# Pair loop of a hybrid decoder step: the token mix of keys and values read from PSUM by halves, activation tables loaded ahead of waits

### Which function is being tuned?

```python
prev = concat([shift0[:, None, :], p[:, :-1]], axis=1)      # the token before
xs = p + (prev - p) * mu_shift                              # token mix
r, wl, k, v, al = split(xs)
w = -softplus(-(w0 + tanh(wl) @ w_decay2)) - 0.5
decay = exp(-exp(w))
a = sigmoid(a0 + al @ w_a2)
kk = k * k_k                                                # per head of 64
kk = kk * rsqrt(maximum(sum(kk * kk, -1), 1e-24))
k = k * (1 + (a - 1) * k_a)
S, o = wkv_scan(S0, r, decay, k, v, kk, a)                  # delta-rule state update
o = group_norm(o) + sum(r * k * r_k, -1) * v                # the bonus
```

### What was edited?

Keys and values: ScalarE now writes one copy, scaled by mu, in place of the plain one and the one scaled by 1 - mu. VectorE reads the projection from PSUM, scales it by 1 - mu and adds the copy read one column back, in two halves with a semaphore count each. The squares of the keys are issued before the scaled copy `kkq`, which has its own semaphore. Tiny activations of one column with Ln (after the gates) and with Sigmoid (before the last gram copy) are put in. The bonus product comes before gram W1 in VectorE's list.

```diff
+        q.memset(tV[:, SEQ:SS], 0.0)
...
         def lora(i):
...
-                pe.wait_ge(v_sb, 2 * i)
+                pe.wait_ge(v_mix, 2 * i)
...
         def values(i):                       # TensorE
...
-                pe.wait_ge(k_sb, 2 * i + h + 1)
+                pe.wait_ge(k_mix, 2 * i + h + 1)
...
         # ScalarE
+        def before(mu_t, mu, b, halves_done, ready):
+
+            halves_done(0)
+            a.activation(mu_t[:, 1:HT + 1], b[0][:, 0:HT], ACT.Copy, scale=mu).then_inc(ready, 1)
+            halves_done(1)
+            a.activation(mu_t[:, HT + 1:SEQ + 1], b[1][:, 0:SEQ - HT], ACT.Copy, scale=mu)
+            a.activation(mu_t[:, SS + 1:TS + 1], b[1][:, SEQ - HT:HT], ACT.Copy, scale=mu).then_inc(ready, 1)
+
+        def table_for(function):
+            act.drain()
+            a.activation(M.eps[:, 1:2], M.eps[:, 0:1], function)
...
         def keys(i):
             if i > 0:
-                act.wait_ge(k_mix, i)
-            shifted(pxk, tk, col("om_k", i), bank[0:2], lambda h: act.wait_ge(k_mm, 2 * i + h + 1), k_sb)
+                act.wait_ge(k_mix, 2 * i)
+            before(muk, col("mu_k", i), bank[0:2], lambda h: act.wait_ge(k_mm, 2 * i + h + 1), k_sb)
 
         def key_squares(i):
-            act.wait_ge(k_mix, i + 1)
+            act.wait_ge(k_mix, 2 * i + 2)
             if i > 0:
                 act.wait_ge(norm_mm, i)
                 act.wait_ge(bd_ok, i)
-            a.activation(kkq[:, :], ks[:, :], ACT.Copy, scale=col("k_k", i))
             a.activation(kk2[:, :], ks[:, :], ACT.Square, scale=col("k_k", i)).then_inc(kk_ok, 1)
+            a.activation(kkq[:, :], ks[:, :], ACT.Copy, scale=col("k_k", i)).then_inc(kkq_ok, 1)
...
         def values(i):                       # ScalarE
             if i > 0:
-                act.wait_ge(v_mix, i)
-            shifted(pxv, tv, col("om_v", i), bank[0:2],
+                act.wait_ge(v_mix, 2 * i)
+            before(muv, col("mu_v", i), bank[0:2],
                     lambda h: act.wait_ge(v_mm, i + 1) if h == 0 else used(act, M, N_KV(i)), v_sb)
...
             if i == 0:
                 latent_root()
+            elif more:
+                table_for(ACT.Ln)
             grams(g, "K0", "K1")
...
+            if i < NP - 1:
+                table_for(ACT.Sigmoid)
             grams(g, "O")
...
         # VectorE
+        def mixed(t, b, om, mu_t, h):
+
+            if h == 0:
+                return stt(t[:, 0:HT], b[0][:, 0:HT], om, mu_t[:, 0:HT], ALU.mult, ALU.add)
+            stt(t[:, HT:SEQ], b[1][:, 0:SEQ - HT], om, mu_t[:, HT:SEQ], ALU.mult, ALU.add)
+            return stt(t[:, SS:TS], b[1][:, SEQ - HT:HT], om, mu_t[:, SS:TS], ALU.mult, ALU.add)
+
         def mix_keys(i):
-            dve.wait_ge(k_sb, 2 * i + 2)
-            v.tensor_copy(pxk[:, SS:SS + 1], col("ss_k", i))
-            v.tensor_copy(M.shc[:, 8 + i, :], pxk[:, SEQ:T + 2:SS - SEQ + TD])
+            ts(muk[:, SS:SS + 1], col("ss_k", i), col("mu_k", i), None, ALU.mult)
             dr()
             if i > 0:
-                dve.wait_ge(kk_ok, i)
-            stt(ks[:, :], pxk[:, 0:TS], col("mu_k", i), tk[:, :], ALU.mult, ALU.add).then_inc(k_mix, 1)
+                dve.wait_ge(kkq_ok, i)
+            dve.wait_ge(k_sb, 2 * i + 1)
+            mixed(ks, bank[0:2], col("om_k", i), muk, 0).then_inc(k_mix, 1)
+            dve.wait_ge(k_sb, 2 * i + 2)
+            v.tensor_copy(M.shc[:, 8 + i, :], bank[1][:, SEQ - HT - 1:HT:TD])
+            mixed(ks, bank[0:2], col("om_k", i), muk, 1).then_inc(k_mix, 1)
...
         def mix_values(i):
...                                           # as mix_keys, into tV, from muv
...
-            grams(g, "W0", "W1")
+            grams(g, "W0")
             if more:
                 bonuses(i)
+            grams(g, "W1")
```

More of the change, by code:

```diff
@@ L389, in pairs @@
     lsq, rkv = M.xsq, M.rx
-    pxk, tk, ks, pxv, tv = sb("pxk", T + 2), sb("tk", TS), sb("ks", TS), sb("pxv", T + 2), sb("tv", TS)
+    muk, ks, muv = sb("muk", T + 2), sb("ks", TS), sb("muv", T + 2)
     pxr, tr, r, rkp = sb("pxr", 74), sb("tr", 73), sb("r", 73), sb("rkp", 73)
@@ L408, in pairs @@
         sem(n) for n in ("sa_sb", "k_sb", "k_mix", "L_ok", "ex_ok", "kk_ok", "kf_ok", "kk_max", "rooted", "bd_ok", "v_sb", "v_mix", "r_sb", "r_ok", "rk_ok", "bonus_ok"))
-    qa_ok = sem("qa_ok")
+    qa_ok, kkq_ok = sem("qa_ok"), sem("kkq_ok")
     gram_act, gram_dve, sp_at, sp_z, sp_br, sp_a, sp_w, sp_o, lat_out = (
@@ L492, in _ @@
             q.memset(t[:, TS:SS + C], 0.0)
+        q.memset(tV[:, SEQ:SS], 0.0)
         q.memset(rB[:, 1, TD:C], 0.0)
         q.memset(zI[:, NC, TD:C], 0.0)
-        for t in (pxl, pxk, pxv):
+        for t in (pxl, muk, muv):
             q.memset(t[:, 0:1], 0.0)
-        for t in (tl, tk, tv):
+        for t in (tl, ks):
             q.memset(t[:, SEQ:SS], 0.0)
@@ L623, in gram @@
             if job in ("S", "V0"):
-                pe.wait_ge(*((r_ok, g + 1) if job == "S" else (v_mix, g + 1)))
+                pe.wait_ge(*((r_ok, g + 1) if job == "S" else (v_mix, 2 * g + 2)))
             b = job_bank(M, g, job)
@@ L690, in _ @@
             if i == NP - 1:
-                pe.wait_ge(v_sb, 2 * NP)
+                pe.wait_ge(v_mix, 2 * NP)
         wide_tiles(pe, nc, M, N_ZA, hT[:, :, W0:T], bank[1:3], range(2))
@@ L913, in unscaled @@
         def unscaled(i):
-            dve.wait_ge(kk_ok, i + 1)
+            dve.wait_ge(kkq_ok, i + 1)
             stt(nb[:, :], kkq[:, :], -1.0, sa[:, 1, :], ALU.mult, ALU.mult)
@@ L939, in mix_values @@
         def mix_values(i):
-            dve.wait_ge(v_sb, 2 * i + 2)
-            v.tensor_copy(pxv[:, SS:SS + 1], col("ss_v", i))
-            v.tensor_copy(M.shc[:, 16 + i, :], pxv[:, SEQ:T + 2:SS - SEQ + TD])
+            ts(muv[:, SS:SS + 1], col("ss_v", i), col("mu_v", i), None, ALU.mult)
             dr()
@@ L945, in mix_values @@
                 dve.wait_ge(gram_mm, len(JOBS) * (i - 1) + JOBS.index("A0"))
-            stt(tV[:, 0:TS], pxv[:, 0:TS], col("mu_v", i), tv[:, :], ALU.mult, ALU.add).then_inc(v_mix, 1)
+            dve.wait_ge(v_sb, 2 * i + 1)
+            mixed(tV, bank[0:2], col("om_v", i), muv, 0).then_inc(v_mix, 1)
+            dve.wait_ge(v_sb, 2 * i + 2)
+            v.tensor_copy(M.shc[:, 16 + i, :], bank[1][:, SEQ - HT - 1:HT:TD])
+            mixed(tV, bank[0:2], col("om_v", i), muv, 1).then_inc(v_mix, 1)
         def mix_receptance(i):
```

### What does the profiler show before the change?

The page is one execution under the profiler, slowest core; times in us unless marked ns, Lnnn a source line. Parts: engine busy times, 40 slices in busy tenths (PEclk is TensorE's granted clock), DMA queues, the critical chain, the costliest instruction groups (busy, mean ns, idle before and its releaser), DMA issues.

```text
span 665.8 us, 18453 instructions; the slowest of 8 cores (642.2 to 665.8 us)
## 1 busy us (share of the span) xinstructions
PE 562.6 (84%) x7350; PEld 468.1 (70%) x7350; DVE 258.6 (39%) x618; ACT 244.2 (37%) x561; POOL 140.2 (21%) x246
## 2 busy tenths in 40 slices
PE   0799888989998888989678799989899897776887
PEld 0468667878777776878666799878744465765777
DVE  0542262544435373543203522534012275444432
ACT  3234436465665646365220211360017443112000
POOL 1000040000000488300148865000001000434200
PEclk9999998999999999999776678768689999899969
DMA  8999175576172444627895425135003640989640
GB/s 210 290 327 311 69 218 173 130 217 155 21 199 53 136 112 109 172 48 190 199 313 191 154 96 96 58 117 211 1 0 126 216 166 0 289 303 333 220 150 21
DMA packets 75044, 106.54 MB, mean 160 GB/s; under 512 B 57432, under 2 KB 58096, under 8 KB 66384
## 3 DMA queue, kind: packets, MB, share of 16 engines
q1 hardware_dynamic: 70816, 92.25, 45.4%
q0 software_dynamic: 2800, 10.85, 5.6%
q10 hardware_dynamic: 1344, 2.27, 1.3%
HBM read 90.25 MB, written 15.10 MB: 158 GB/s over the span
## 4 chain that ended last, share of the span: by engine, by line
PE 67%; issue 10%; DVE 7%; DMA 7%; ACT 5%; SPq 2%; DVEq 2%; ACTq 0%; POOLq 0%
PE bank L530 17%; PE bank L143 11%; PE bank L367 8%; DMA ring<-in_panels 4%; PE bank L1422 3%; PE bank L1383 3%; PE bank L1336 3%; PE bank L1406 2%; DMA hT<-in_x 2%; PE bank L1319 1%; PE bank L576 1%; PE bank L1337 1%; PE bank L246 1%; PE bank L1394 1%; PE bank L1442 1%
## 5 line engine op out<-in xcount | busy, mean ns | idle before, releaser
L530 PE MATMUL bank<-hT,ring 128*128 128x260 f32 x512 | 116.6, 385 | 4.6 <-ACT pa_sa L739 4.6
L530 PEld LDWEIGHTS bank<-hT,ring 128*128 128x128 f32 x512 | 96.2, 190 | 21.1 <-issue 6.6
L143 PE MATMUL bank<-hT,ring 128*64 128x72 f32 (+1 forms) x1376 | 58.5, 252 | 15.4 <-issue 9.2
L143 PEld LDWEIGHTS bank<-hT,ring 128*64 128x64 f32 x1376 | 54.4, 159 | 21.7 <-issue 21.0
L1071 POOL TENSOR_TENSOR prelude<-prelude,solver_tmp 128x31 f32<-128x31 f32 (+15 forms) x62 | 37.5, 604 | 9.5 <-POOL solver_tmp L1069 1.0
L1069 POOL TENSOR_TENSOR solver_tmp<-prelude 128x31 f32<-128x31 f32 (+15 forms) x62 | 34.2, 552 | 8.9
L1026 POOL DMA_DIRECT2D prelude<-rec_a x1 | 0.6, 592 | 119.0 <-DMA rec_b<-pa_kbT 119.0
L894 DVE TENSOR_TENSOR_SCAN pa_L<-pa_seg,pa_sa 128x521 f32<-128x521 f32 x8 | 10.5, 1314 | 38.0 <-ACT pa_sa L739 38.0
L1976 ACT COPY work<-bank 128x256 f32<-128x256 f32 x18 | 6.6, 372 | 46.9 <-PE bank L367 46.1
L1336 PE MATMUL bank<-work 128*128 128x128 f32 x128 | 22.8, 309 | 0.1
L2032 DVE SCALAR_TENSOR_TENSOR work<-bank,dec,work 128x64 f32<-128x64 f32 x72 | 14.9, 276 | 20.2 <-PE bank L367 17.0
(11 more groups left out here) (400 smaller groups left out, 1185.3 us busy)
## 6 DMA issues: line engine op xcount, KB each, us to landing
ring<-in_panels SPq DMA_DIRECT2D x57, 1024.0 KB, 8.0
cache<-in_panels SPq DMA_DIRECT2D x4, 1024.0 KB, 11.0
rec_z<-pa_zI SPq DMA_DIRECT2D x8, 288.0 KB, 5.9
rec_b<-pa_kbT SPq DMA_DIRECT2D x8, 288.0 KB
rec_v<-pa_akV SPq DMA_DIRECT2D x8, 288.0 KB, 5.2
rec_w<-pa_kVd SPq DMA_DIRECT2D x8, 288.0 KB, 4.8
hT<-in_panels SPq DMA_DIRECT2D x2, 1024.0 KB, 8.9
cache<-rec_z SPq DMA_DIRECT2D x7, 256.0 KB, 6.7
```

Of the source, the lines that this page charges most:

```text
L143: last = mm(out[h], w[:, h], rhs, start=start, stop=stop)
L530: last = mm(out, w[:, k, :], hT[:, k, cols], start=(k == 0), stop=(k == KT - 1))
```

### What were the times without the change?

| what | value |
|---|---|
| time, median of 3 runs | 707.29 us |
| the three runs | 715.65, 672.9, 707.29 us |
| time of the profiled execution | 667.35 us |
| span of its slowest core (core 5) | 665.8 us |
| mean granted TensorE clock, cores 0 to 7 | 0.925 0.924 0.934 0.934 0.908 0.910 0.934 0.941 |
| PE busy | 562.6 us (84%) |
| PEld busy (weight loads) | 468.1 us (70%) |
| DVE busy | 258.6 us (39%) |
| ACT busy | 244.2 us (37%) |
| POOL busy | 140.2 us (21%) |
| chain that ended last | PE 67%, issue 10%, DVE 7%, DMA 7%, ACT 5% |

### Did it help?

Change in run time: -4.6%.

The changed kernel takes 640.93 us, the median of 4 runs (639.95 to 646.33). The kernel before, with one more run, has a median of 690.47 us (672.9 to 715.65, 4 runs). The ratio of the comparable runs (those of 672.9 and 673.65 us for the kernel before) is 0.9536, 95% interval 0.9445 to 0.9627: 4.6% faster. The profiled execution took 641.33 us, against 667.35 us before.

A forecast was written before the change was run, and what follows sets the result against it. TensorE was taken to bound the pair loop; of 20.3 us of its waits, 9 to 10, 3.5 and perhaps 3 us go, taken as 17 us off the 707.3 us median: about 690 us, range 648 to 701 us.

The forecast's parts named there:

- Step 1: Pair loop: TensorE bounds it, and four of its waits, 20.3 us together, can be given back, 16 to 17 us.
- Step 2: Norms waiting for the squares, 11.2 us over seven pairs: shortening ScalarE's and VectorE's chain takes back 9 to 10 us.
- Step 3: Early table loads: all 3.5 us of the sigmoid wait go; the exponentials' load, 1.28 us, leaves the path to the keys.
- Step 4: Bonus matmul and next low-rank matmul waits: values half a mix earlier, bonus product one gram sooner, perhaps 3 of 5.6 us.
- The rival, an Ln table without Exp: ScalarE's chain: two more 1.28 us loads a pair, ending near 712 us; slower by over 2% given 0.08.

### Why the mechanism was right and the total off

**The main cause of the measured outcome** is that TensorE, which bounds the pair loop, no longer waits in it for the other engines' short chains. A turn of the loop, where nothing else disturbed it, went from 28.9 to 26.45 us. The 2.4 us are four parts, each measured by taking it alone out of the changed kernel, and they add up to 2.35: 0.74 us for the early table loads, 0.75 for the mix by halves out of PSUM, 0.61 for the squares ahead of the scaled keys, 0.25 for the earlier bonus product. With the table loads alone added to the kernel before, a turn took 28.1 us.

**Step 1, TensorE's waits in the loop are what can be given back: right.** The forecast summed four waits of TensorE to 20.3 us and took 16 to 17 of them (its terms, 9 to 10, 3.5 and 3, make 15.5 to 16.5). The six full turns became 15.1 us shorter in the mean of the eight cores and the last turn 2.2 us, 17.3 us together.

**Step 2, the squares' gap gives 9 to 10 us: right in size, one term with luck.** Before each turn's norms TensorE waited for the squares of the mixed keys. Forecast: a copy of 0.36 us goes, half a mix of 0.38 runs during the projection, and about 0.6 of the scaled copy moves behind, 1.3 to 1.4 us a turn. Over seven turns the wait fell from 11.1 to 0.5 us, by 10.6. With the mix as it was and the rest changed the norms waited 0.70 us, with the scaled keys first and the rest changed also 0.70, with both as before and only the table loads early 1.31, and with all changed under 0.1. So mix and order are worth about the same, and neither closes the gap without the other. The order gave what its row said, 0.61 us a turn. The mix gave its 0.7 us by other terms than forecast, as one plain turn of each trace shows. ScalarE's copies behind the projection fell from 0.96 to 0.63 us, near the 0.36 forecast. The part of the mix left on the path fell from 0.76 only to 0.60 us, 0.16 in place of 0.38. ScalarE's next instruction starts 0.36 us after the mix, against 0.21 before, because ScalarE still copies a gram. The hand-over from ScalarE's copies to the mix, in no term of the forecast, fell from 0.48 to 0.18 us, since tiny copies on VectorE left the path, and made up for that.

**Step 3, the table loads: the sigmoid's right, the exponentials' without effect in a plain turn.** The forecast took back all of TensorE's wait for the first sigmoid, and all of it went. The exponentials' load, which the forecast also moved out of the way of the keys, left ScalarE's path too, but with the table loads alone added to the kernel before the wait for the squares only fell from 1.39 to 1.31 us in a plain turn, because ScalarE was in time for the projection's second half before: its copy began at 199.09 us, 0.24 us behind the start of the gram that follows the projection (198.85), and in the changed kernel 0.17 us behind it. The Trainium skill, "ScalarE: Activation LUTs", section "What ACT_TABLE_LOAD costs", puts a switch at a load of 1283 ns and a drain of about 1380 ns. The trace agrees on the load, 1283 ns in every row. It shows no second part: the first sigmoid began 1.45 us after the low-rank matmul with the load between them (189.23 to 190.68) and 0.17 us after it with the load done early (183.24 to 183.41), a difference of 1.28 us, and here the measurement decides.

**Step 4, 3 of 5.6 us for the bonus and the receptance product ahead of it: mis-sized.** In the mean of the cores these waits fell from 5.28 to 3.49 us over six turns, by 1.8 us. The bonus gave 1.3 of it: putting it back behind the gram brought its wait back from 0.21 to 0.46 us a turn, so its place gives this and the mix of the values nothing. The half mix of the values saved on VectorE did not bring the receptance product forward in a plain turn, since there VectorE waits 0.57 us for ScalarE's receptance copies, which stayed. It did so only beside GpSimd's solver (below). TensorE's "issue" waits grew from 1.10 to 1.69 us, but in another execution of the changed kernel they were 1.2 us, so they are not shown to be a cost of the change.

**The rival, an Ln table without Exp: it did not come about.** The forecast's way to a slower kernel was two more loads a turn. There were 14 loads in the loop before and 14 after, all of these at the early places; the Ln and the exponentials shared one. The Trainium skill, same page, section "Table sets: the hidden batching unit", has a set that holds both, and the trace agrees.

**Where it failed: from the sum to the total.** The forecast subtracted 17 us from a median of 707.3 us and gave 690 us, 648 to 701. The kernel took 640.93 us, below that range, and the ratio says 4.6% where 17 us is 2.4%. The failed step is the base: "From the median of 707.3 us, 17 us less" took the median of three runs spread over 43 us as the time of a kernel whose profiled execution took 667.35 us. The spans depend on the granted clock more than on the change. When both kernels ran in turn on another chip, cores at a clock of 0.93 or over took 646.2 us before and 626.4 us after, 19.8 us or 3.1% less; cores at 0.81 to 0.86 took 689.0 and 672.6 us. There the medians were 695.93 and 658.09 us, 5.4% apart, since 44 of 88 core spans of the kernel before were under a clock of 0.87 and only 10 of 64 of the changed one. (In the lower group the clocks are not quite equal, 0.833 and 0.846.) So about 3 of the 4.6% are shown to be the work saved. The rest goes with the clock that was granted: in the profiled executions the slowest core had 0.910 before and 0.927 after. Whether the change itself brings a better clock is open: three variants of the changed kernel, 0.25 to 0.74 us a turn slower than it, had 8 of 24, 8 of 40 and 16 of 48 spans under 0.87, which is no clear order.

**What the forecast did not have: the gaps were dearer in turns where GpSimd works.** The last two of the six full turns, most of them beside GpSimd's solver, gained 3.1 and 3.5 us, not 2.4. In the first of them the squares' wait was 1.6 us before, against 1.38 in a plain turn, and the wait for the receptance product fell from 1.80 to 0.86 us. In the second the squares' wait was 2.3 us, and rows at a low clock added 1.1 us in the mean. Two things made that wait longer. One is ScalarE: it reached the projection's second half up to 1 us late, with the exponentials' table load in its row, and with the table loads alone moved early the wait was 1.55 us. So here that load was on the path, and the forecast's reason for moving it held. The other is VectorE. In the kernel before, the mix read two operands in SBUF; all rows of it and of the new first half (ns min/median/max, core 5 of the kernel before and core 6 of the changed one):

```profile
L905 DVE SCALAR_TENSOR_TENSOR pa_ks<-pa_pxk,vec,pa_tk x8: 761/764/1023, 84.7 to 293.5; 128x521 f32<-128x521 f32 x8
```

```profile
L918 DVE SCALAR_TENSOR_TENSOR pa_ks<-bank,vec,pa_muk x8: 486/489/490, 82.8 to 274.4; 128x260 f32<-128x260 f32 x8
```

The old one stretches to 1023 ns beside GpSimd's solver, and the same mix of the values to 1.22 us; the new one, with one operand from PSUM, took 0.49 us in the same turn with GpSimd busy throughout. The Trainium skill, "GPSIMD Engine Reference", section "Specifications", says GpSimd shares its SBUF interfaces with VectorE, with contention for VectorE instructions with two SBUF inputs; the trace agrees. No run varied GpSimd's work alone, so that it is the cause rests on these rows. In one such turn the wait before reached 2.57 us, and TensorE's clock was low right after it (PE's timeline, then a window on that stretch, all of the kernel before):

```profile
265.64 2.00 PE L367 MATMUL bank<-pa_kk,cst 64*64 64x260 f32 x8 [2.57 <-ACT pa_kk L753]
267.40 1.91 PE L367 MATMUL bank<-cst,pa_tV 64*64 64x64 f32 x36
```

```profile
265.60:269.20 3.60, 3.56 (x44) 2.88 (x44) 3.52 (x8) 0.48 (x3) 2.87 (x6) 0.54 0.00 0
269.20:276.40 7.20, 7.20 (x36) 6.00 (x32) 2.80 (x7) 3.00 (x8) 3.80 (x4) 1.00 0.56 152
```

At a granted clock of 0.54, near the 1.2 GHz level, norms of 1.10 us took 2.00 and the gram behind them 1.91 in place of 1.24: 1.6 us on top of the gap. In that turn three of eight cores had such slow norms before (1.66, 2.00 and 1.96 us), none after. Another core waited 2.72 us and kept its clock, so the wait's length alone does not decide it.

### What carries over to other kernels?

Where one engine bounds a loop, list its waits in one turn, and read the chain behind each one row by row: an instruction that can go behind the one waited for, or half of one that can run during the matmul, is worth its own duration at most, until the gap is closed (the scaled copy gave 0.61 of its 0.73 us). Count the hand-overs between engines as well. Move a table load ahead of the wait it follows; it is worth the wait it covers, 0.7 us here in a plain turn, not its own 1.28 us. And before a forecast of a total, see whether the base is one state of the clock or several, and forecast the difference at equal clock.

### What did the runs show of the hardware?

- A `scalar_tensor_tensor` of VectorE with both tensors in SBUF (128x521, fp32) took 0.76 us alone and 0.82 to 1.22 us beside GpSimd's elementwise work in the kernel before; of 16 with one tensor in PSUM (128x260, one core) none took over 0.491 us.
- The part behind the pair loop took 360 to 374 us at a granted clock of 0.88 to 0.91 and 378 to 389 us at 0.82 to 0.83, in one kernel.
- Held-back cores also ran whole turns at a granted clock of 0.81. With the mix as before, core 4 took 31.5 us for turns that took 27.2 us on others:

```profile
157.00:188.00 31.00, 30.53 (x320) 25.90 (x318) 12.12 (x34) 17.11 (x48) 0.00 (x0) 0.81 0.34 80
```
